# Post-norm and residual store of an output projection, per token tile instead of per pass

## The edit

Column blocks 0 to 5 run as before. Blocks 6 and 7 are interleaved by tile: tile 0 with block 6 and 7, tile 1 with block 6 and 7, and so on; both weight units are asked for before. After the two blocks of tile i the reduction, square root, reciprocal, scaling and store of tile i-1 are issued, and those of tile 7 at the end. Each tile has its own buffer object for its sums of squares. The furthest weight unit allowed by this stage is the second of the next pass, where it was the third. The interior of a matmul group, the evictions and the stores are the same instructions.

```diff
-            itd = 0
+            nonlocal_itd = [0]
...
-            for grp, tiles in enumerate((range(0, 8),)):
-                Bq = B_ssq[grp]
...
-                for v in range(8):
-                    uo = gbase + 21 + v
-                    need(uo)
-                    allow(uo + 3)
...
-                    for i in tiles:
...
-                        fw.op("pe", fo, reads=[B_ring[so]] + B_yTa + B_yTb, writes=[B_pb[bank]])
...
-                        if itd % 2 == 0:
-                            pump()
-                t0_, t1_ = tiles[0], tiles[-1] + 1
...
-                for i in tiles:
...
+            B_sq8 = B_ssq8
+
+            def d_group(v, i):
+                nonlocal_itd[0] += 1
+                bank = nonlocal_itd[0] % 4
+                uo = gbase + 21 + v
+                so = uo % NRING
...
+                fw.op("pe", fo, reads=[B_ring[so]] + B_yTa + B_yTb, writes=[B_pb[bank]])
+                fw.op("act", lambda h: h.activation(out=sqj2[:], in_=pb[bank][:, 0:UW], func=AF.Square, accum_out=ssq[:, i, v:v + 1]),
+                      reads=[B_pb[bank]], writes=[B_sqj2, B_sq8[i]])
+                fw.op("dve", lambda h: h.tensor_tensor(out=yout[:, i, v * UW:(v + 1) * UW], in0=pb[bank][:, 0:UW],
+                                                       in1=gbc[:, v * UW:(v + 1) * UW], op=ALU.mult),
+                      reads=[B_pb[bank], B_gbc], writes=[B_yout[i]] + arenaB[i])
+                if nonlocal_itd[0] % 2 == 0:
+                    pump()
+
+            def d_final(i):
+                Bq = B_sq8[i]
+                fw.op("dve", lambda h: h.tensor_reduce(out=ssd[:, i:i + 1], in_=ssq[:, i, :], axis=AX.X, op=ALU.add), reads=[], writes=[Bq])
+                fw.op("act", lambda h: h.activation(out=msd[:, i:i + 1], in_=ssd[:, i:i + 1], func=AF.Sqrt, bias=epsc, scale=1.0 / D), reads=[B_eps], writes=[Bq])
+                fw.op("dve", lambda h: h.reciprocal(out=rstd2[:, i:i + 1], in_=msd[:, i:i + 1]), reads=[], writes=[Bq])
+                if i % 2 == 0:
+                    fw.op("dve", lambda h: h.tensor_scalar(out=yout[:, i, :], in0=yout[:, i, :], scalar1=rstd2[:, i:i + 1], scalar2=None, op0=ALU.mult),
+                          reads=[Bq], writes=[B_yout[i]])
+                else:
+                    fw.op("act", lambda h: h.activation(out=yout[:, i, :], in_=yout[:, i, :], func=AF.Copy, scale=rstd2[:, i:i + 1]),
+                          reads=[Bq], writes=[B_yout[i]])
+                orow = ps * PT + 128 * i
...
+                    h.dma_start(out=y_d[orow:orow + 128, :], in_=yout[:, i, :], accum_op=ALU.add).then_inc(sem, 16)
+                eng.ops.append(run)
+                B_yout[i].r.append((sem, cnt, f"dma:st{i}"))
+
+            for v in range(6):
+                uo = gbase + 21 + v
+                need(uo)
+                allow(uo + 3)
+                for i in range(8):
+                    d_group(v, i)
+            need(gbase + 21 + 7)
+            allow(gbase + 21 + 7 + 2)
+            for i in range(8):
+                d_group(6, i)
+                d_group(7, i)
+                if i >= 1:
+                    d_final(i - 1)
+            d_final(7)
```

More of the change, by code:

```diff
@@ L324, in build_program @@
         B_qtr = mk("qtr", 2); B_gz = mk("gz", 2); B_ptA = mk("ptA", 2); B_ptB = mk("ptB", 2)
-        B_dn = mk("dn", 2); B_rd = B_dn; B_yn = mk("yn", 2); B_yout = mk("yout", 8); B_ssq = mk("ssq", 2)
+        B_dn = mk("dn", 2); B_rd = B_dn; B_yn = mk("yn", 2); B_yout = mk("yout", 8); B_ssq = mk("ssq", 2); B_ssq8 = mk("ssq8", 8)
         B_sqj2 = Buf("sqj2"); B_xr = mk("xr", 2); B_yo2 = mk("yo2", 8)
@@ L885, in emit_all @@
             fw.dma("sp", gbc[:], gpost_d.partition_broadcast(128), "gbc", writes=[B_gbc])
-            itd = 0
+            nonlocal_itd = [0]
             arenaB = {0: B_hT, 1: B_hT, 2: B_hT, 3: B_hT, 4: B_hT + [B_KT], 5: [B_KT, B_VAB], 6: [B_VAB, B_rope], 7: [B_rope]}
-            for grp, tiles in enumerate((range(0, 8),)):
-                Bq = B_ssq[grp]
[L890 to L893, removed]
-                for v in range(8):
-                    uo = gbase + 21 + v
-                    need(uo)
-                    allow(uo + 3)
-                    so = uo % NRING
-                    for i in tiles:
[L900 to L909, removed]
-                        fw.op("pe", fo, reads=[B_ring[so]] + B_yTa + B_yTb, writes=[B_pb[bank]])
[L911 to L915, removed]
-                        if itd % 2 == 0:
-                            pump()
-                t0_, t1_ = tiles[0], tiles[-1] + 1
-                fw.op("dve", lambda h, t0_=t0_, t1_=t1_: h.tensor_reduce(out=ssd[:, t0_:t1_], in_=ssq[:, t0_:t1_, :], axis=AX.X, op=ALU.add), reads=[], writes=[Bq])
-                fw.op("act", lambda h, t0_=t0_, t1_=t1_: h.activation(out=msd[:, t0_:t1_], in_=ssd[:, t0_:t1_], func=AF.Sqrt, bias=epsc, scale=1.0 / D), reads=[B_eps], writes=[Bq])
-                fw.op("dve", lambda h, t0_=t0_, t1_=t1_: h.reciprocal(out=rstd2[:, t0_:t1_], in_=msd[:, t0_:t1_]), reads=[], writes=[Bq])
-                for i in tiles:
[L923 to L941, removed]
@@ new lines, in emit_all, with fo @@
+            if ps + 1 < NPASS:
+                for j in range(3):
+                    a_dma(j, ps + 1)
+                xpref["done"] = True
+            B_sq8 = B_ssq8
[4 more added lines that the diff above has]
+                so = uo % NRING
+                def fo(h):
+                    ins = None
+                    for c in range(16):
+                        src = yTa if c < 8 else yTb
+                        ins = h.matmul(pb[bank][:, 0:UW], lhsT=src[:, c % 8, i * 128:(i + 1) * 128], rhs=ring[so][:, c, :],
+                                       start=(c == 0), stop=(c == 15))
+                    return ins
+                fw.op("pe", fo, reads=[B_ring[so]] + B_yTa + B_yTb, writes=[B_pb[bank]])
[6 more added lines that the diff above has]
+                    pump()
@@ new lines, in d_final, with run @@
+            def d_final(i):
[10 more added lines that the diff above has]
+                orow = ps * PT + 128 * i
+                eng = fw.E["pool"]
+                wl = fw._emit_waits(eng, fw._deps([B_yout[i]] + B_ycp, [], []))
+                sem, cnt = fw.dma_sems[f"st{i}"]
+                cnt += 16
+                fw.dma_sems[f"st{i}"] = (sem, cnt)
+                def run(h, wl=wl, sem=sem, orow=orow):
+                    for (s_, v_) in wl:
+                        h.wait_ge(s_, v_)
+                    h.dma_start(out=y_d[orow:orow + 128, :], in_=yout[:, i, :], accum_op=ALU.add).then_inc(sem, 16)
+                eng.ops.append(run)
+                B_yout[i].r.append((sem, cnt, f"dma:st{i}"))
```

## What the kernel has to compute

```python
D_MODEL = 2048; BATCH = 4; SEQ = 4096
h = rms_norm(x, g_pre)
proj = einsum('bsd,de->bse', h, w_in) + bias            # 5376 columns
u, v_g, z_a, q, k, v_a, z_b = split(proj)
y_a = chunked_spatial_gating(u, v_g, ...) * silu(z_a)   # chunks of 128
q = rope(q, positions); k = rope(k, positions)
y_b = sliding_window_attention(q, k, v_a, sinks) * silu(z_b)   # window 128
y = einsum('bse,ed->bsd', concatenate([y_a, y_b]), w_out)      # the part touched
x = x + rms_norm(y, g_post)                                    # the part touched
```

## Baseline

| what | value |
|---|---|
| time, median of 3 runs (lowest to highest) | 1369.56 us (1368.17 to 1371.93) |
| the profiled execution's own time | 1376.08 us |
| its span, slowest core (all cores) | 1374.5 us (1347.6 to 1374.5) |
| PE / VectorE / ScalarE / GpSimd busy | 72% / 47% / 28% / 33% |
| HBM read / written by the core | 164.45 MB / 33.55 MB |
| stores of `y`, 16 of 1024 KB, issue to landing, median | 35.0 us |

### Profiler output for the unedited kernel

How to read it: one execution, slowest core, us unless ns; L and a number is a source line. 1 busy time by engine, 2 the same in 40 slices (tenths; PEclk the granted TensorE clock), 3 DMA queues, 4 the chain that set the end, 5 groups by cost and what they waited for, 6 DMA issues and landing times.

```text
span 1374.5 us, 19666 instructions; the slowest of 8 cores (1347.6 to 1374.5 us)
## 1 busy us (share of the span) xinstructions
PE 987.7 (72%) x7043; PEld 630.8 (46%) x7098; DVE 640.0 (47%) x872; ACT 387.8 (28%) x804; POOL 460.1 (33%) x321
## 2 busy tenths in 40 slices
PE   1286669899877874999207857899987787399930
PEld 0275534344433432888206744344443343288820
DVE  1266732334668866222315582333466776722220
ACT  2241120001544543222514112000154454322230
POOL 1223230233557564322401221114355755532020
PEclk9998889999989986999658988899998898699975
DMA  8944419774233131845897321987323304153049
GB/s 259 274 149 123 123 31 162 197 215 131 63 123 123 33 122 54 268 139 165 166 168 223 123 88 36 155 217 241 124 68 116 123 8 147 35 155 119 2 78 166
DMA packets 127103, 182.48 MB, mean 133 GB/s; under 512 B 2592, under 2 KB 121504, under 8 KB 121760
## 3 DMA queue, kind: packets, MB, share of 16 engines
q1 hardware_dynamic: 124384, 147.68, 35.2%
q0 software_dynamic: 2624, 33.56, 14.1%
HBM read 164.45 MB, written 33.55 MB: 144 GB/s over the span
## 4 chain that ended last, share of the span: by engine, by line
PE 41%; DVE 12%; DMA 11%; POOL 10%; issue 8%; another core or an unknown queue 8%; ACT 6%; DVEq 0%; SPq 0%; ACTq 0%; POOLq 0%
PE pb L907 17%; PE pb L788 6%; DMA stg<-w_in 5%; PE pb L716 4%; POOL ring L395 4%; PE pb L708 3%; DMA y<-arena 3%; PE pb L762 3%; PE pb L646 3%; PE pb L545 2%; POOL cscr L839 2%; DVE cscr L859 2%; DVE vn L508 2%; POOL cscr L775 2%
## 5 line engine op out<-in xcount | busy, mean ns | idle before, releaser
L395 POOL TENSOR_SCALAR ring<-stg 128x2048 bf16<-128x2048 f32 x116 | 227.8, 1964 | 484.4 <-DMA stg<-w_in 226.2
L788 PE MATMUL pb<-arena,ring 128*128 128x512 bf16 x498 | 130.3, 421 | 19.4 <-DVE scr L793 17.2
L907 PE MATMUL pb<-ring,yTa 128*128 128x256 bf16 x1024 | 135.2, 276 | 9.5 <-DVE vn L864 9.5
L545 PE MATMUL pb<-ring,arena 128*128 128x256 bf16 x1024 | 124.8, 285 | 18.8 <-DVE vn L565 18.8
L913 DVE TENSOR_TENSOR arena<-pb,gbc 128x256 f32<-128x256 f32 x128 | 54.4, 425 | 176.7 <-ACT sqj L911 176.7
L907 PE MATMUL pb<-ring,vn 128*128 128x256 bf16 x1024 | 134.8, 275 | 0.0
L859 DVE RECIPROCAL cscr<-cscr 128x256 f32<-128x256 f32 x64 | 111.9, 1748 | 38.9 <-ACT cscr L857 38.9
L716 PE MATMUL pb<-arena,ring 128*128 128x512 bf16 x504 | 117.0, 383 | 6.7 <-POOL ring L395 6.3
L545 PEld LDWEIGHTS pb<-ring,arena 128*128 128x128 bf16 x1024 | 103.4, 102 | 37.2 <-issue 21.5
L708 PE MATMUL pb<-arena,ring 128*128 128x512 bf16 x496 | 116.9, 386 | 1.4 <-issue 0.7
L524 PE MATMUL pb<-ident_b,vn 128*128 128x128 bf16 x288 | 24.7, 254 | 129.1 <-DVE stat L503 103.9
(11 more groups left out here) (112 smaller groups left out, 1291.9 us busy)
## 6 DMA issues: line engine op xcount, KB each, us to landing
stg<-w_in SPq DMA_DIRECT2D x84, 1024.0 KB, 6.6
stg<-w_out SPq DMA_DIRECT2D x32, 1024.0 KB, 6.7
y<-arena POOLq DMA_DIRECT2D x16, 1024.0 KB, 35.0
cscr<-x SPq DMA_DIRECT2D x10, 1024.0 KB, 10.6
scr<-x SPq DMA_DIRECT2D x8, 1024.0 KB, 12.2
gbc<-g_pre SPq DMA_DIRECT2D x2, 1024.0 KB, 9.6
gbc<-g_post SPq DMA_DIRECT2D x2, 1024.0 KB, 9.6
arena<-cpb SPq DMA_DIRECT2D x1, 1664.0 KB, 19.5
```

Of the source, the lines that this page charges most:

```text
L395: fw.op("pool", lambda h, dst=dst, s_=s_, sc=sc: h.tensor_scalar(out=dst, in0=stg[s_][:], scalar1=sc, scalar2=1.0, op0=ALU.mult, op1=ALU.m ...
L545: ins = h.matmul(pb[bank][:, uu * UW:(uu + 1) * UW], lhsT=hT[:, c, i * 128:(i + 1) * 128], rhs=ring[gu % NRING][:, c, :], start=(c == 0), ...
L788: ins = h.matmul(pb[2][:], lhsT=ring[szb][:, c, cc * 128:(cc + 1) * 128], rhs=hT[:, c, t0:t0 + 512], start=(c == 0), stop=(c == 15))
L907: ins = h.matmul(pb[bank][:, 0:UW], lhsT=src[:, c % 8, i * 128:(i + 1) * 128], rhs=ring[so][:, c, :], start=(c == 0), stop=(c == 15))
```

## A guess before measuring

The prediction took the kernel to be bound by its output stores where the change acts. Gains of 21 us at the end and 20 at the pass boundary, less 2, made 39 us: 1330 us, range 1310 to 1347.

## Timing with the edit

Change in run time: -2.7%.

The changed kernel takes 1333.04 us (median of 10 runs) against 1370.72 us for the kernel before measured with it: a ratio of 0.9731, 95% interval [0.9711, 0.9751]. That is 36.9 us less (1370.72 x 0.0269). Every ratio leaves out executions in which the cores of a die showed a lower granted clock and took longer; the medians of times do not. The time was saved at the two places that the prediction named, the end of the kernel and the boundary between its passes. The table gives medians over the eight cores, read from their timelines. "Boundary" is from the last matmul of the first pass's output projection to the first matmul of the second pass's value projection (L624); "tail" is from the last matmul of the second output projection to the end of the span; issues, the copy and the landing are counted from the last matmul of the pass. An x tile is 128 tokens of the next pass's input.

What follows compares the result with a forecast made beforehand.

Steps and rivals of the forecast that it cites:

- the stores bound the kernel: End of the last pass: eight 1 MB output stores need 52.5 us, about 6.5 us each, with no compute engine working.
- The head start: Output projection's end: tile 0's store issues 21 us earlier relative to the last matmul, moving the kernel's end by 21 us.
- the same head start: Boundary between the passes: stores leave earlier before their source is overwritten; counted as 20 us, since loads share DMA engines.
- The finer post-norm: Output projection: smaller reductions, square roots and reciprocals per tile on ACT and DVE, counted as 1 us of delay.
- the shorter weight prefetch: Next pass: one unit of weights less is prefetched, counted as 1 us of cost.
- The way to the other side: Per-tile post-norm stalls PSUM reuse, POOL holds back weight casts; 16 finals cost 3 us each, about 1400; slower 0.04.
- The sum: Whole kernel: 21 us at the end plus 20 at the boundary minus 2 of costs, 39 us saved, so 1330.

## Looking back

### Why the prediction was right

The main cause is the earlier issue of the stores; nothing else in the change moved the time. The first store of the last pass issues 15.7 us ahead of the last matmul instead of 5.4 us behind it, and the kernel goes from 1370.72 to 1333.04 us. With the interleaved order and the per-tile post-norm kept, but all finals after the last matmul, it took 1366.68 us (ratio 1.0005 to before); with the post-norm early but the stores held for the last matmul it took 1364.05 us (0.9982).

- *Where the change acts the stores bound the kernel.* Right. Eight stores keep the DMA engines full for about 55 us from the first issue, in every variant of the last pass (52.7 us before, 54.9 us after, 55.8 us with three blocks interleaved). The Trainium skill's page "Trainium Kernel Development and Optimization", section "Key Constraints", says that transfers issued from SyncE, ScalarE and GpSimd all run on the same 16 DMA engines; the trace agrees, with the stores of GpSimd at 70.6% and the loads of SyncE at 30.3% of the engines' time at the boundary.
- *The head start is 21 us, and the end moves by it.* Right: 21.1 us at the issue, 18.9 us at the end (the tail, from the last matmul to the end, went from 58.1 to 39.2 us). The end moves by the head start and not by all of the stores' time because they need those 55 us from the first issue on, and tiles are finished every 3.5 us, faster than the 6.9 us (54.9 / 8) in which one store drains. Interleaving three column blocks instead of two moved the first issue by another 10.4 us and the tail by another 9.5 us, and the kernel took 1319.84 us (ratio 0.9658).
- *At the pass boundary the same head start is worth 20 us.* The mechanism was right, the term too large: the boundary, from the last matmul of the first pass's output projection to the first matmul of the next pass's value projection, went from 149.6 to 133.7 us, 15.9 us. It counted the head start as carried through the boundary nearly whole, and it was not. The wait for the stores did shrink by more than that, the first copy into the memory that these stores read coming 23.6 us sooner; but the next pass's x tiles (its input, 128 tokens each), issued only after the pass's last matmul, share the DMA engines with the same stores, and their waits rose from 12.1 to 26.6 us. What the boundary gains is above all the DMA time that the stores get ahead of the last matmul, 15.7 of the 21.1 us: in the other 5.4 us, between the last matmul and the first store, the engines of the kernel before were 0.60 busy with loads already. The stores left behind the last matmul fell from 8.39 to 5.86 MB, an estimated 15 us at the 5.8 us per MB that they took there. The engines were full (0.96 and 1.00 busy) until the last x tile had landed, 88.9 us behind the last matmul before and 73.8 us after, and the boundary ended some 60 us later in both (medians of eight cores).
- *Is it bytes, or the wait for one buffer?* Bytes, for the most part. Without the first pass's stores the boundary was 106.7 us long, and the fifth, sixth and ninth x tile landed 5.6 us after their issue (median), where the fifth and sixth took 26.3 us with the change. With the fourth x tile loaded ahead of the output projection, that tile's 12 us wait was gone, yet the boundary was 132.2 us, only 1.5 us shorter; one tile less to load there is an estimated 4 us at 3.9 us per MB, and where the rest of it went is not shown. On the Trainium skill's page "DMA: Bandwidth & Descriptors", section "Queues, rings and completion order", an engine takes packets in turn from the queues that have work; that on the slowest core the fifth x tile landed 49.4 us behind the last matmul, ahead of the last store at 55.0 us though issued 12.7 us after it, agrees with that, and no run here shows the turns themselves.
- *The finer post-norm delays matmuls by 1 us, the shorter weight prefetch costs 1 us.* The first was not seen: the output projection takes 114.2 us before and after. The second was not seen with late stores (the boundary was 148.7 against 149.6 us with the lower weight limit). With early stores it was not tried by itself, but the bytes show a price: the loads from the last matmul to the landing of the last x tile rose from 10.03 to 10.58 MB with the change, an estimated 2 us at the 3.6 us per MB that loads took there, and to 12.58 MB with three blocks interleaved, whose limit is one unit lower still. There 1.6 MB more of stores had left before the last matmul, by these rates 9 us less, against 7 us more for the loads; the boundary gained only another 1.3 us. No run tried the limit apart from the third block.
- *The way to the other side*, in-order VectorE and ScalarE stalling PSUM reuse, did not occur: in the last 15 us of matmuls PE is busy 14.52 us. Its price was also summed too low: 16 finals that each cost 3 us of PE are 48 us, which makes about 1418 us and not 1400.
- *The sum.* 18.9 and 15.9 us make 34.8 us of the 36.9 us measured; the interval of the ratio reaches from 34.1 to 39.6 us, so no third gain is needed. The stretch between boundary and second output projection, which the change does not touch, was 2.5 us longer in the profile of the kernel before (387.6 against 385.1 us), but it took 384.2 us in the kernel with all finals late, which gains nothing. The two gains add: with the last pass alone changed the kernel took 1350.02 us (ratio 0.9875).

### What to carry to other kernels

When a run of stores ends a kernel with all engines idle, ask when the first store can issue and whether the next ones come faster than one drains: then the end moves by the head start of the first, not by the overlap of all. Inside the kernel the same head start is worth less, because the loads of the next stage stand in the same DMA engines; add up the bytes there before counting a shorter wait as time, since taking away one wait may only hand it to the next tile. What counts there is how many bytes leave before the engines would be full anyway, and a change that also pushes weight loads into that stretch can take the gain back, as interleaving a third block did at the boundary.

### What the runs showed of the hardware

A megabyte added to HBM by an accumulating store cost more DMA time than a megabyte loaded. At the boundary 8.39 MB of stores took 70.6% of 71 us, 6.0 us per MB (0.706 x 71 / 8.39), and 5.45 MB of loads 30.3%, 3.9 us per MB. With the engines to themselves the stores took 6.1 us per MB (0.91 busy for 30 us at 149 GB/s) and the loads 3.0 us (57.9% of 62 us for 12.12 MB). No plain store of this size was run beside them, so how much of the difference is due to the adding stays open. Full DMA engines did not slow the matmuls beside them: with the DMA share at 1.04 the granted clock was 1.00 and the 64 groups took 114.2 us as before.
